# Other paces in the plan that orders TensorE's and ScalarE's steps of an expert-retrieval layer

**Trace summary.** One profiled execution on the slowest core, in us unless ns is written; L12 is line 12 of the kernel. 1 busy time (PEld: TensorE's weight loads), 2 busy tenths in 40 slices (PEclk: granted clock), 3 DMA queues, 4 the chain that ended last, 5 costly groups with the idle time before them and its releaser, 6 DMA issues.

```text
span 4055.1 us, 36430 instructions
## 1 busy us (share of the span) xinstructions
PE 3866.5 (95%) x12776; PEld 2211.7 (55%) x12776; DVE 2628.7 (65%) x5808; ACT 688.7 (17%) x1591; POOL 1447.8 (36%) x1180
## 2 busy tenths in 40 slices
PE   8999889999988989999998999999999899999998
PEld 1555556666656744444445545666666674444443
DVE  2682558998777955454445944998977894445444
ACT  1111011111334620000001221111143460000000
POOL 0110003554556634444320000455545663434331
PEclk9999899999989999999999999999999999999999
DMA  9452037999999999999972101899999999999994
GB/s 333 160 195 83 8 128 286 331 334 342 342 379 396 405 365 353 341 355 358 329 259 83 42 31 46 313 333 325 343 351 384 410 404 345 363 352 345 352 326 168
DMA packets 377653, 1155.57 MB, mean 285 GB/s; under 512 B 28720, under 2 KB 163360, under 8 KB 346360
## 3 DMA queue, kind: packets, MB, share of 16 engines
q0 software_dynamic: 170016, 618.96, 41.5%
q1 hardware_dynamic: 198368, 483.93, 32.7%
q10 hardware_dynamic: 9088, 50.37, 3.0%
HBM read 1055.68 MB, written 97.40 MB: 284 GB/s over the span
## 4 chain that ended last, share of the span: by engine, by line
PE 75%; DMA 10%; DVE 10%; POOL 3%; issue 1%; ACT 1%; SPq 0%; DVEq 0%; POOLq 0%
PE bank L744 74%; DMA ring<-in_peer_v,work 4%; POOL ring L696 3%; DMA ring<-in_peer_u,q_t 3%; DVE diag L1519 2%; DVE ring L1484 1%; DVE bc L1533 1%; DMA ring<-in_peer_u,work 1%; DVE bc L1531 1%; DVE ring L1651 1%; DMA bc<-peer_gates 1%; DMA ring<-in_ada_w 1%; DVE ring L1494 0%; DMA peer_gates<-work 0%; ACT hT L1050 0%
## 5 line engine op out<-in xcount | busy, mean ns | idle before, releaser
L744 PE MATMUL bank<-hT,ring 128*128 128x352 f32 (+3 forms) x5696 | 1691.8, 456 | 3.3 <-ACT hT L1050 3.3
L744 PEld LDWEIGHTS bank<-hT,ring 128*128 128x128 f32 x5696 | 1058.7, 193 | 560.7 <-issue 83.0
L696 POOL DMA_INDIRECT ring<-in_peer_u,work x512 | 753.3, 1471 | 1360.2 <-DVE ring L1484 1075.0
L744 PE MATMUL bank<-ring,work 128*128 128x512 f32 x2016 | 868.8, 592 | 0.0
L1519 DVE SCALAR_TENSOR_TENSOR diag<-ring,work,diag 128x1024 f32<-128x1024 f32 x508 | 652.5, 1285 | 96.5 <-DMA ring<-in_peer_v,work 84.4
L696 POOL DMA_INDIRECT ring<-in_peer_v,work x512 | 557.2, 1088 | 296.0 <-issue 155.2
L1484 DVE SCALAR_TENSOR_TENSOR ring<-ring,work 128x1024 f32<-128x1024 f32 x512 | 623.9, 1219 | 49.2 <-DMA ring<-in_peer_u,work 48.9
L744 PEld LDWEIGHTS bank<-ring,work 128*128 128x128 f32 x2016 | 383.0, 190 | 482.2 <-issue 482.2
L1050 ACT ACTIVATE work<-bank 128x352 f32<-128x352 f32 (+3 forms) x528 | 274.6, 522 | 1560.3 <-PE bank L744 1513.9
L744 PE MATMUL bank<-work 128*128 128x512 f32 x1056 | 461.4, 597 | 9.7 <-DVE work L1561 9.7
L1560 DVE COPY work<-bc 128x128 f32<-128x128 f32 x64 | 14.5, 227 | 663.7 <-DMA work<-peer_acts 443.7
(11 more groups left out here) (178 smaller groups left out, 2077.1 us busy)
## 6 DMA issues: line engine op xcount, KB each, us to landing
ring<-in_peer_ut SPq DMA_DIRECT2D x128, 1024.0 KB, 8.4
ring<-in_peer_vt SPq DMA_DIRECT2D x42, 2048.0 KB, 9.9
peer_gates<-work ACTq DMA_DIRECT2D x48, 1024.0 KB, 8.7
bc<-peer_gates SPq DMA_DIRECT2D x32, 1536.0 KB, 22.3
work<-in_peer_vt SPq DMA_DIRECT2D x22, 2048.0 KB, 10.3
peer_acts<-work SPq DMA_DIRECT2D x60, 704.0 KB, 6.3
work<-peer_acts SPq DMA_DIRECT2D x60, 704.0 KB, 13.9
ring<-in_ada_w SPq DMA_DIRECT2D x12, 2048.0 KB, 14.4
```

Of the source, the lines that this page charges most:

```text
L696: nc.gpsimd.indirect_dma_start(row, None, table, bass.IndirectOffsetOnAxis(ap=at, axis=0)).then_inc(s, 16)
L744: return nc.tensor.matmul(out, lhsT, rhs, start=start, stop=stop, **kw)
```

**Starting point.**

| what | us |
|---|---|
| time, median of 3 runs (lowest, highest) | 4049.79 (4048.28, 4056.04) |
| profiled execution: its own time, its span | 4056.96, 4055.1 |
| TensorE matmul busy, VectorE busy | 3866.5 (95%), 2628.7 (65%) |
| layer 0: first product, first one-hot, end of last one-hot, first value product | 555.84, 1064.84, 1442.60, 1469.58 |
| layer 1: first product, first value product | 2470.22, 3379.93 |
| layer 0, TensorE idle ahead of scatters for a one-hot, 540 to 1480 | 33.5 in 15 waits |
| mean busy share of the DMA engines, 1100 to 1443 | 0.97 to 1.02 |

**Task.**

```python
def peer(h, w_q, sub_keys, u_tab, v_tab):     # h: 640 tokens x 1024; 16384 experts
    q = (x @ w_q).reshape(T, PEER_HEADS, 2, PEER_DQH)
    scores = jnp.einsum('thsd,hskd->thsk', q, sub_keys)
    s, i = lax.top_k(scores, PEER_TOPK)       # 8 heads, two sides of 128 keys, best 16
    cand = s[:, :, 0, :, None] + s[:, :, 1, None, :]
    cidx = i[:, :, 0, :, None] * PEER_NKEYS + i[:, :, 1, None, :]
    top, sel = lax.top_k(cand.reshape(...), PEER_TOPK)
    idx = jnp.take_along_axis(cidx.reshape(...), sel, axis=-1)
    g = jax.nn.softmax(top, axis=-1)
    ...
        a = jax.nn.gelu(jnp.einsum('td,thkd->thk', xb, u_tab[ib]))
        w = gb * a
        return jnp.einsum('thk,thkd->td', w, v_tab[ib])
```

**Modification.** Only the numbers of the model change, and with them the order of the common list. A u product counts 4.73 us (5.16 x 352/384) instead of 4.95, a query product 9.15 instead of 8.9, a score 0.45 instead of 0.6, a scatter 1.08 instead of 1.1. VectorE's model starts at 28 instead of 20 us; it runs at 0.957 of its listed costs up to the first one-hot and at 1.1 from there on, instead of 1.03 throughout. A scatter is listed 8 us behind its one-hots instead of 3. All scatters are listed ahead of the last six u products instead of the last four.

```diff
-LATE = 4
+LATE = 6
+BEHIND = 8
+PACE = {True: 0.957, False: 1.1}
+BEGIN = 28.0
...
-        COST = {"q": 8.9, "u": 5.4 * DU / DT}
+        COST = {"q": 9.15, "u": 5.16 * DU / DT}
...
-            ready, clock, begun = [], 20.0, [0.0] * SCORE_LEAD
+            ready, clock, begun, choosing = [], BEGIN, [0.0] * SCORE_LEAD, True
...
-                clock += 1.03 * w
+                choosing = choosing and kind != "hot"
+                clock += PACE[choosing] * w
...
-                    ready.append((clock + 3, "scatter", a, b))
+                    ready.append((clock + BEHIND, "scatter", a, b))
...
-                    now += {"score": .6, "turn": .5, "scatter": 1.1}.get(step[0], 0)
+                    now += {"score": .45, "turn": .5, "scatter": 1.08}.get(step[0], 0)
```

**After the run.** New time over old: 1.0015, so close to no change.

| | before | after |
|---|---|---|
| time, median of 17 runs each (lowest, highest), us | 4051.49 (4042.83, 4056.04) | 4055.41 (4050.27, 4063.57) |
| ratio to before, 95% interval | | 1.0015 (1.0008, 1.0022) |
| profiled execution: its own time, its span, us | 4056.96, 4055.1 | 4051.99, 4050.1 |

The change made the kernel slower by 0.15%, about 6 us (the medians lie 3.9 us apart, the means 5.8). The two profiled executions stand the other way round, since single executions of either kernel differ by more than that: the one of before began its first product, a query product, 7.6 us later (555.84 against 548.21), ahead of anything that the change touches. All marks are us after that first product.

What follows compares the result with a forecast made beforehand. Bounds: ScalarE's exponentials behind products in choosing, VectorE and its gathers in the one-hot stretch. Choosing about 10 us earlier, values 4.5 later: net -5 per layer, -10 for two, giving 4040 us, range 4018 to 4062.

Steps and rivals of the forecast that it cites:

- Choosing ends about 10 us earlier: Stretch before the first one-hot: with true costs the plan's mark moves from near 510 to near 499 us.
- The one-hot stretch should keep its 378 us: First to last one-hot: bound by VectorE and gathers, so unchanged; last one-hot near 1433 instead of 1442.6.
- slack: One-hot stretch: TensorE's 33.5 us of idle ahead of scatters is mostly slack; filling it gains little by itself.
- Six take about 29.5, so values start some 4.5 us later: Behind the last scatter: six u products replace four (20.0 us plus 5.1 waiting), delaying value products 4.5 us per layer.
- The sum: Whole kernel: earlier choosing less later values, net -5 us per layer, -10 for two layers.
- the side: Whole kernel: faster, with chance 0.5; the same 0.25, slower 0.25.
- The strongest way to the other side: Late one-hot stretch: late scatters hold VectorE to pace 1.1, losing the 10 us; about 4062 us; slower 0.25.

**Why the prediction was wrong.**

**The main cause.** The two more u products behind the last scatter. A scatter is the matmul that spreads the gates of four tokens over the experts by their one-hots; behind the last one the gates go to memory and come back before the first value product, and the plan lists independent u products to cover that time. In the kernel before, this way is the wait that ends last there:

```profile
L600 SPq DMA_DIRECT2D bc<-peer_gates x2: 377/406/435, 1452.8 to 1464.9; - x2
  DVE work L1560: 15.3, 1
```

VectorE, which makes the weights of the value products, waits 15.3 us for the loads of the gates; four u products cover most of it, TensorE waits another 5.1 us, and the value products start 26.9 us after the start of the last scatter. Six products take 30.5 us, which is longer than that way, so they become what the value products wait for: 32.9 us (32.1 in layer 1). With six products put into the kernel before, and nothing else, the ratio was 1.0015 (1.0006 to 1.0024), the same as the whole change's 1.0015; with all of the change but four products again it was 1.0001 (0.9992 to 1.0011). So the rest of the change, which was to gain 10 us per layer, gained nothing.

**Choosing ends about 10 us earlier: right.** Choosing is the stretch up to the first one-hot. It ended 8.1 us earlier in layer 0 and 9.5 in layer 1; VectorE's waits for ScalarE's exponentials fell from 32.6 to 24.6 us. The mark was worked out from the listed costs, and here a list's mark was a good guide, as the engine that walks it was never idle: TensorE was busy for all of this stretch.

**"The one-hot stretch should keep its 378 us": this step failed.** From the first to the last one-hot it took 382.0 us instead of 376.9 in layer 0 and 382.6 instead of 372.4 in layer 1, so that the last one-hot came 3.0 us earlier and 0.7 us later, and not 10 earlier. Even the 3.0 is no more than executions differ: with six products put into the kernel before, the old order of the one-hots ended at 882.8 / 881.0, and the new one at 883.1 / 882.6.

The prediction had taken TensorE's idle time in this stretch for slack, and filling it for free. But the products that fill it need weights, and their loads use the DMA engines that bring VectorE its gathers, which were busy already (a share of 0.97 before, 0.98 after). In the first 40 one-hots of layer 0 TensorE did 97 more matmuls, six u products' worth at 16 each. What was moved there, by GpSimd's queue (q0, with the gathers) and by SyncE's (q1, with the loads), and the loads of u weights, before:

```profile
q0 software_dynamic: 14632, 53.26, 61.2%
q1 hardware_dynamic: 3567, 23.41, 26.0%
ring<-in_peer_ut SPq DMA_DIRECT2D x16, 1024.0 KB, 9.6
```

And after:

```profile
q0 software_dynamic: 14734, 53.68, 60.2%
q1 hardware_dynamic: 4187, 27.22, 28.3%
ring<-in_peer_ut SPq DMA_DIRECT2D x20, 1024.0 KB, 8.9
```

Four more loads, and 90.6 MB instead of 86.3 in all, at the same rate of 381 and 378 GB/s: by these rows an estimate of 11 us, and the 40 one-hots took 237.8 us instead of 228.3. VectorE's waits for gathers rose there from 50.3 to 55.6 us, and 2.6 us of waits for TensorE came to them. Behind the 41st one-hot fewer loads were left, VectorE's waits for gathers fell from 11.1 to 2.8 us, and 4.3 us came back; its own work, 137.8 of 145.4 us, is most of that stretch.

In the five kernels that load all of the u table (before, after, and three that change one number of either) the first one-hot lay between 499.9 and 510.6 us and the 41st between 735.5 and 739.1. Loading only a quarter of its columns in the kernel before brought the 41st to 711.7 / 714.1 with the first one-hot still at 510.6 / 509.6 and nearly the same work of VectorE (173.5 us instead of 175.2), so it is the bytes that hold this mark. With a quarter loaded in both kernels the changed order was still 2.6 / 8.5 us ahead at the 41st, where with full loads it was 1.3 / 1.8 behind. So the loads account for most of the lost lead but, in layer 0, not for all; no run moved the six products alone. This agrees with the Trainium skill, "DMA: Bandwidth & Descriptors", section "Issuing engines are not separate DMA queues": transfers begun by the sync and by the GpSimd engine end on the same 16 DMA engines and interleave. Here the u loads go by the sync engine and the gathers by GpSimd, and taking bytes from the loads shortened the first 40 one-hots from 228.3 to 201.1 us.

**"Six take about 29.5, so values start some 4.5 us later": right, a little small.** The distance from the last scatter to the first value product grew by 6.0 and 5.1 us. One term was missing: without the wait ahead of them the value products took 659.5 us instead of 661.4 and 662.0. Before, TensorE stood idle in several short waits around the last scatters and in the long one behind them; from 1466.8 to 1473.5, the last 2.8 us of that wait and the first 3.9 us of the value products, its granted clock was 0.50, the lower of the two levels of 1.2 and 2.4 GHz, and 1.00 behind that. After the change it was 1.00 from 1438 on, through six products and into the value products. The first 48 matmuls of the value products took 22.81 us before and 20.87 after, which is the whole of the difference in layer 0. So four products with a wait lose about 2 us more than the wait itself.

**The sum.** Predicted were -10 + 4.5 per layer. The traces show, from the first product to the end of the last value product, (-3.0 + 6.0 - 1.9) + (+0.6 + 5.1 - 2.5) = +4.3 us, and the timed runs 0.15%, or 6 us. The range held the time; the side was wrong, since the gain was given back to a full DMA and the loss was not.

**The strongest way to the other side** was that late scatters hold VectorE to the plan's pace. There is some of it: VectorE's waits for TensorE between the first and the last one-hot were 0.7 us in layer 0 and none in layer 1 before, and 6.3 / 5.1 after the change, and 10.9 in each layer with all of the change but four products. What they cost is open, as the last one-hot came hardly later for them (882.9 / 883.4 with the 10.9 us). Listing the scatters 3 us behind their one-hots, with the rest of the change kept, made the kernel slower (1.0032, 1.0019 to 1.0045), so the distance of 8 us is not the loss. With a quarter of the u table loaded the order does hold VectorE: 149.3 us for the one-hots from the 41st on against 143.2, with 12.0 us of waits for TensorE. Why 3 us is worse than 8 by about 0.17% was not followed to the end: the last one-hot comes 2.0 and 3.5 us later with it.

**What to carry to other kernels.**

Work listed behind the last producer of a round trip should be about as long as the round trip: here the trip was about 25 us, four products (20 us) left a wait of 5 and six (30 us) overshot by as much, and TensorE has no wait left there in the profile while the end moves out. Five products were not tried.

Idle time that a better plan fills is a gain only if the engine with the idle time sets the end. And the work that fills it brings its own transfers: ask what pins the next mark, and if it is bytes through a full DMA, count the bytes that the moved work pulls into the stretch. To see that, compare when the same instruction comes, counted from the start of the stage, in kernels that start it at different times, and multiply each stretch by its rate.

**What was not expected of the hardware.**

The busy share of the DMA engines did not fall with the bytes where VectorE waited for them. With three quarters of the u loads' bytes taken away it went from 0.97 to 0.96 in the first 40 one-hots, and the time for the same gathers fell by 27 us. In choosing, whose length hardly changed (508.7 and 510.6 us), it did fall, from 0.82 to 0.70. So a share near 1 did not tell how much of the time would go with fewer bytes; bytes and GB/s told it.
